# Prompt attention three units ahead in place of two, with more homes for the shares

## The chip, the cores and the metric

The kernel runs on one core of a Trainium2 chip. A core has five engines that run their own instruction lists in order and meet through semaphores: TensorE (PE in the profile, its weight loads PEld), VectorE (DVE), ScalarE (ACT), GpSimd (POOL) and SyncE (SP, which here only starts DMAs). The metric is the device time of one execution in microseconds (us).

## What is computed

One inference step of two layers for a prompt of 512 tokens and 32 sampled tokens (8 sequences of 4). Layer 0 mixes tokens with sparse attention, layer 1 with a gated linear recurrence; each layer then has a convolutional FFN, two layer norms and a per-layer input. All of it is float32. The change touches the prompt's attention of layer 0 alone:

```
s_s = einsum(q, k_sel) * ATTN_SCALE;  p_s = masked_softmax(s_s, s_pos <= q_pos);  o_s = p_s @ v_sel
s_w = einsum(q, k_win) * ATTN_SCALE;  p_w = masked_softmax(s_w, 0 <= dist <= 512); o_w = p_w @ v_win
o   = g0 * o_c + g1 * o_s + g2 * o_w          # o_c: the same over 31 compressed keys
```

With 512 tokens there are eight blocks of 64 and the sixteen best are chosen, so `s_s` runs over all earlier keys, as `s_w` does.

## The kernel before

The kernel streams the weights of all matrices through a ring, splits each operand into a hi part and a lo part (hi is a rounded copy, lo the difference) and adds three products of the parts for each matrix product. The prompt's attention stands between the projections of layer 0 and the attention of the sampled tokens. While it runs, the weight ring HI/LO and the buffer X are idle and hold other things.

The attention goes over 64 **units** u. A unit is one head and one block i of 128 queries; it has two sets of scores (r = 0 for the chosen blocks, r = 1 for the window), each 128 by 128(i+1). Four units with one i make a group; groups alternate, i = 0, 3, 0, 3, ... for units 0 to 31 and i = 1, 2, 1, 2, ... for units 32 to 63. Units with i = 0 or 1 are *narrow* and have one block of transposed shares, the others are *wide* and have two. What is done for a unit, and where (lines of the kernel before):

- PE, `scores(u)` (L1892 to L1894): the scores into a PSUM bank pair, chosen by u mod 2; it waits until the exponentials of u-2 are done (`p_ready`).
- DVE, `neg_max(u)` (L1214): the negated row maxima.
- ACT, `exps(u)` (L799): the exponentials, called **shares** here, from PSUM into the buffer PB, with their row sums. PB has two places, for u mod 2; so `exps(u)` waits until the transposes of u-2 have read them (`pt_done`).
- DVE, `one_over_sum(u)` (L1220): the reciprocals of the sums; it waits for `exps(u)`.
- POOL (L598): the shares times the reciprocal and the gate.
- PE, `trans(u, r, m)` (L1902): transposes of the shares, block m into PSUM bank 4 + m mod 2; it waits until the lo split of block m-2 is done (`pt_dve`).
- ACT, the hi copy of a block (L827) into PTSH, DVE, the lo split (L1089) into PTSL. These buffers have two halves, for even and odd groups.
- PE, `values` (L1950), a quarter of the group before in each step; `cmp_values` (L1936); ACT `out_hi` (L816) and DVE `out_lo` (L1089) for a group's sums.

Step u of the loop stands on each engine as: PE `scores(u+2)`, `trans(u)`, `values`; ACT hi copies of u, `exps(u+2)`; DVE `neg_max(u+2)`, lo splits of u, `one_over_sum(u+2)`. At some steps the compressed keys' own scores, masks, transposes and scales are in between (`cmp_...`). The order on each engine is as written; nothing reorders it.

Of the kernel before, what the change touches and what calls it, by code (L numbers as in the profile page):

```python
# [17 lines left out]
F32 = mybir.dt.float32  # L18
# [4 lines left out]
ACT = mybir.ActivationFunctionType  # L23
AX_X = mybir.AxisListType.X

P = 128
# [91 lines left out]
def build(nc, a, outs):  # L118
    ctx = ExitStack()
    with ctx:  # L120
# [8 lines left out]
        RING_AT = nc.sbuf_base  # L129
# [4 lines left out]
        X_AT = nc.sbuf_base  # L134
# [4 lines left out]
        IDENT, ONES = sb("IDENT", P), sb("ONES", P)  # L139
# [49 lines left out]
                  for name, base in (("SEL1", GH_AT), ("WIN1", GL_AT))]  # L189
        KEPT = [[CACHE[:, 0:4096], CACHE[:, 4096:8192]], CACHE1]  # L190

        def kept(hb, r):

            return KEPT[hb][r].rearrange("p (b n c) -> p b n c", b=4, n=PAGES)
# [111 lines left out]
        def unit(u):  # L306

            i, j0, gg = group(u // 4)
            return i, j0 + u % 4, gg

        def narrow(u):

# [18 lines left out]
        def blocks_done(u):  # L331

            return FIRST_BLOCK[u] + (1 if narrow(u) else 2)

        def scores_of(u, r=None):

            w = P * (unit(u)[0] + 1)
            if narrow(u):
                both = PS[:, 2 * (u % 2), 0:2 * w].rearrange("p (r k) -> p r k", r=2)
            else:  # L340
                both = PS[:, 2 * (u % 2):2 * (u % 2) + 2, 0:w]
            return both if r is None else both[:, r, :]
# [161 lines left out]
        def _(pool):  # L504
# [81 lines left out]

            pool.dma_start(outs["win_old"], a["win_copy"]).then_inc(out_dma, 16)

            P4 = PB.rearrange("p (u r k) -> p u r k", u=2, r=2)
            for u in range(64):  # L590
                i, j, gg = unit(u)
                w = P * (i + 1)
                pool.wait_ge(c_ready, u + 1)
                for r in range(2):
                    pr = P4[:, u % 2, r, 0:w]
                    c = 160 + 2 * (u % 2) + r
                    g0 = 48 * i + 3 * (2 * j + gg) + 1 + r
                    g.tensor_scalar(pr, pr, SMALL[:, c:c + 1], GT[:, g0:g0 + 1], ALU.mult, ALU.mult).then_inc(ps_ready, 1)  # L598

# [56 lines left out]
        def _(act):  # L656
            s = nc.scalar
# [133 lines left out]
            def exps(u):  # L791

                w = P * (unit(u)[0] + 1)
                act.wait_ge(negmax_ready, u + 1)
                if u >= 2:
                    act.wait_ge(pt_done, blocks_done(u - 2))
                for r in range(2):
                    c = 2 * (u % 2) + r
                    ins = s.activation(P4[:, u % 2, r, 0:w], scores_of(u, r), ACT.Exp,  # L799
                                       bias=SMALL[:, 16 + c:17 + c], accum_out=SMALL[:, 64 + c:65 + c])  # L800
                    if r == 0:
                        chain.did(ins)
                ins.then_inc(p_ready, 1)
# [14 lines left out]
            cmp_exp(0)  # L818
            exps(0)
            exps(1)  # L820
            for u in range(64):
                n = u // 4
                if u % 4 == 0 and n >= 2:
                    out_hi(n - 2)
                for m, r in blocks_of(u):
                    act.wait_ge(pt_done, m + 1)
                    s.activation(side_by_side(PTSH[n % 2], u, r), block_of(u, r, m), ACT.Copy).then_inc(pt_act, 1)  # L827
                if u in CMP_TRANS_AT:
                    cmp_hi_part(CMP_TRANS_AT[u])
                if u < 62:  # L830
                    exps(u + 2)
                if u in CMP_MASK_AT:
                    cmp_exp(CMP_MASK_AT[u])
            out_hi(14)
# [247 lines left out]
        def _(dve):  # L1082
# [128 lines left out]
            def neg_max(u):  # L1211
                dve.wait_ge(s_done, u + 1)
                nm = SMALL[:, 16 + 2 * (u % 2):18 + 2 * (u % 2)]
                v.tensor_reduce(nm, scores_of(u), AX_X, ALU.max, negate=True)\  # L1214
                    .then_inc(negmax_ready, 1)

            def one_over_sum(u):

                dve.wait_ge(p_ready, u + 1)
                v.reciprocal(SMALL[:, 160 + 2 * (u % 2):162 + 2 * (u % 2)],  # L1220
                             SMALL[:, 64 + 2 * (u % 2):66 + 2 * (u % 2)]).then_inc(c_ready, 1)

            def cmp_mask(c):

# [45 lines left out]
            cmp_scale(0)  # L1270
            one_over_sum(0)
            one_over_sum(1)
            for u in range(64):
                n = u // 4
                if u % 4 == 0 and n >= 2:
                    out_lo(n - 2)
                if u < 62:
                    neg_max(u + 2)
                for m, r in blocks_of(u):
                    dve.wait_ge(pt_act, m + 1)  # L1280
                    sub_lo(side_by_side(PTSL[n % 2], u, r), block_of(u, r, m), side_by_side(PTSH[n % 2], u, r), pt_dve)
                if u in CMP_TRANS_AT:
                    cmp_lo_part(CMP_TRANS_AT[u])
                if u < 62:
                    one_over_sum(u + 2)
                if u in CMP_MASK_AT:
                    cmp_mask(CMP_MASK_AT[u])
                if u in CMP_SCALE_AT:
                    cmp_scale(CMP_SCALE_AT[u])
# [491 lines left out]
        def _(pe):  # L1781
# [115 lines left out]
            def trans(u, r, m):  # L1897
                for x, rr in enumerate((0, 1) if r is None else (r,)):
                    kts = unit(u)[0] + 1
                    for kt in range(kts):  # L1900
                        at = (x * kts + kt) * P
                        ins = tr(PS[:, 4 + m % 2, at:at + P], P4[:, u % 2, rr, kt * P:(kt + 1) * P], IDENT[:, :])  # L1902
                return ins

            def cmp_scores(c):

                i = CMP_BLOCKS[c]
                for j in range(NJ):
                    for gg in range(2):
                        for x in range(2):  # L1910
                            ins = mm(PS[:, 6 + c % 2, 64 * j + 32 * gg:64 * j + 32 * gg + 32],
                                     QS2[gg][:, j, i * P:(i + 1) * P], KCD[:, x, gg, :], start=x == 0, stop=x == 1)
                ins.then_inc(sc_done, 1)
# [107 lines left out]
            scores(0)  # L2021
            scores(1)
            cmp_scores(1)
            for u in range(64):
                n = u // 4
                if u < 62:
                    scores(u + 2)
                for m, r in blocks_of(u):
                    pe.wait_ge(ps_ready, 2 * u + 2 if r is None else 2 * u + r + 1)
                    if m >= 2:  # L2030
                        pe.wait_ge(pt_dve, m - 1)
                    trans(u, r, m).then_inc(pt_done, 1)
                if u in CMP_TRANS_AT:
                    cmp_trans(CMP_TRANS_AT[u])
                if n:
                    values(n - 1, u % 4)
                if u in CMP_SCORES_AT:
                    pe.wait_ge(ot_lo, n - 1)
                    cmp_scores(CMP_SCORES_AT[u])
                if u % 4 == 3:  # L2040
                    cmp_values(n)
# [248 lines left out]
```

## Time and profile before

| what | before |
|---|---|
| median of 3 runs | 1760.28 us (1758.5 to 1761.78) |
| the profiled execution, its own time | 1756.2 us |
| its span | 1754.6 us, 31439 instructions |
| PE busy | 1630.3 us, 93% of the span |
| PE weight loads | 1585.8 us, 90% |
| DVE, ACT, POOL busy | 998.3 (57%), 716.6 (41%), 303.0 us (17%) |
| DMA | 148.01 MB, mean 84 GB/s |

The busy share of PE is an average over the whole program. The attention of the prompt lies between some 186 and 380 us of the span, a ninth of it; there the shares of busy time of PE, DVE and ACT are nearer to each other than elsewhere. Ends of matmuls are modelled, so the start of the next instruction says more than a matmul's duration.

### The profile page before, as it was taken

To read this page: it belongs to the slowest core of one execution; us is meant where nothing else is said; L and a number is where in the kernel's file an instruction comes from. 1 tells how busy PE (TensorE), PEld (TensorE's weight loads), DVE (VectorE), ACT (ScalarE), POOL (GpSimd) and SP (SyncE) were. 2 spreads that over 40 slices of the span, in tenths; PEclk is the share of its full clock that TensorE was granted. 3 is DMA by queue.
4 is the path that set the end of the run, shared out by engine and by line. 5 is a ranking of instruction groups with operands and counts; after the bars stand their busy time and mean duration, and the time that the engine had idled before them with its cause. 6 is when DMAs were issued, how large, how long until landed. Compare 5 with 4: busy or idle time off the path is not lost. (4 is left out here: it accounts for less than half of the span.)

```text
span 1754.6 us, 31439 instructions
## 1 busy us (share of the span) xinstructions
PE 1630.3 (93%) x12602; PEld 1585.8 (90%) x12602; DVE 998.3 (57%) x1551; ACT 716.6 (41%) x1308; POOL 303.0 (17%) x758
## 2 busy tenths in 40 slices
PE   8998898987998999999998998799899999999986
PEld 8997777866998999999998998799899999999985
DVE  3344476764786435535557595758753454355562
ACT  4444475862444324313334346434442342233341
POOL 4610242440032102102200000001320121021000
PEclk9999699997999999999999999899899999999998
DMA  7744000033212222222231222131222222222211
GB/s 259 134 137 150 1 1 1 1 116 127 74 60 86 89 79 95 86 85 85 86 104 58 90 74 84 54 117 61 73 85 91 78 97 85 85 85 99 81 61 64
DMA packets 39947, 148.01 MB, mean 84 GB/s; under 512 B 6305, under 2 KB 6321, under 8 KB 39361
## 3 DMA queue, kind: packets, MB, share of 16 engines
q1 hardware_dynamic: 33264, 121.26, 21.3%
q0 software_dynamic: 6544, 24.81, 4.2%
q8 instruction: 100, 1.64, 0.4%
q14 instruction: 39, 0.31, 0.1%
HBM read 140.57 MB, written 9.10 MB: 85 GB/s over the span
## 5 line engine op out<-in xcount | busy, mean ns | idle before, releaser
L1805 PE MATMUL PS<-XH,HI 128*128 128x272 f32 (+1 forms) x1936 | 412.4, 295 | 40.7 <-DVE XL L1089 14.1
L1805 PE MATMUL PS<-XH,LO 128*128 128x272 f32 (+1 forms) x1936 | 405.5, 291 | 0.0
L1805 PE MATMUL PS<-XL,HI 128*128 128x272 f32 (+1 forms) x1936 | 404.9, 291 | 0.0
L1805 PEld LDWEIGHTS PS<-XH,HI 128*128 128x128 f32 x1936 | 311.3, 192 | 44.7 <-DVE LO L448 23.4
L442 ACT ACTIVATE HI<-RAW 128x1024 fp32r<-128x1024 f32 x223 | 235.4, 1057 | 283.0 <-PE PS L1805 259.0
L1805 PE MATMUL PS<-GH,HI 128*128 128x272 f32 (+1 forms) x1504 | 320.1, 295 | 23.2 <-DVE LO L448 8.3
L448 DVE TENSOR_TENSOR LO<-RAW,HI 128x1024 fp32r<-128x1024 f32 x223 | 272.3, 1222 | 102.3 <-ACT HI L442 97.0
L1805 PE MATMUL PS<-GH,LO 128*128 128x272 f32 (+1 forms) x1504 | 315.0, 291 | 0.0
L1805 PE MATMUL PS<-GL,HI 128*128 128x272 f32 (+1 forms) x1504 | 314.2, 290 | 0.0
L1805 PEld LDWEIGHTS PS<-XL,HI 128*128 128x128 f32 x1936 | 309.9, 191 | 0.1
L1805 PEld LDWEIGHTS PS<-XH,LO 128*128 128x128 f32 x1936 | 307.9, 191 | 0.0
L1805 PEld LDWEIGHTS PS<-GH,HI 128*128 128x128 f32 x1504 | 241.7, 192 | 27.1 <-DVE GL L1089 10.6
L1805 PEld LDWEIGHTS PS<-GL,HI 128*128 128x128 f32 x1504 | 240.3, 191 | 0.0
L1805 PEld LDWEIGHTS PS<-GH,LO 128*128 128x128 f32 x1504 | 239.7, 191 | 0.0
L1561 DVE SCALAR_TENSOR_TENSOR ARENA<-ARENA,CWS 128x560 f32<-128x560 f32 x96 | 79.0, 823 | 196.0 <-POOL ARENA L632 196.0
L937 ACT ACTIVATE ARENA<-PS,SMALL 128x512 f32<-128x512 f32 x88 | 60.0, 681 | 185.7 <-PE PS L1805 179.8
L629 POOL COPY ARENA<-ARENA 128x2 f32<-128x2 f32 x96 | 20.3, 212 | 647.7 <-ACT ARENA L939 639.5
L1385 DVE SCALAR_TENSOR_TENSOR X<-X,PS 128x544 f32<-128x544 f32 x44 | 31.7, 721 | 148.6 <-PE PS L1805 148.6
L598 POOL TENSOR_SCALAR ARENA<-ARENA,SMALL 128x128 f32<-128x128 f32 (+3 forms) x128 | 76.6, 608 | 165.0 <-DVE SMALL L1220 165.0
L632 POOL TENSOR_SCALAR ARENA<-ARENA,CWS 128x560 f32<-128x560 f32 x96 | 85.8, 893 | 0.0
L1564 DVE SCALAR_TENSOR_TENSOR ARENA<-ARENA,CWS 128x560 f32<-128x560 f32 x96 | 77.1, 803 | 3.4
L799 ACT ACTIVATE ARENA<-PS,SMALL 128x128 f32<-128x128 f32 (+3 forms) x128 | 66.3, 524 | 18.4 <-DVE SMALL L1214 17.8
(359 smaller groups left out, 1962.6 us busy)
## 6 DMA issues: line engine op xcount, KB each, us to landing
RAW<-in_w_stream SPq DMA_DIRECT2D x223, 512.0 KB, 3.3
ARENA<-in_cache_cmp POOLq DMA_DIRECT2D x32, 128.0 KB, 3.0
out_win_old<-in_win_copy POOLq DMA_DIRECT2D x1, 4064.0 KB, 19.2
X<-in_x SPq DMA_DIRECT2D x4, 544.0 KB, 7.1
X<-in_x POOLq DMA_DIRECT2D x1, 2176.0 KB, 9.2
out_y<-X POOLq DMA_DIRECT2D x1, 2176.0 KB, 6.9
ARENA<-in_cache_sel POOLq DMA_DIRECT2D x16, 128.0 KB, 2.9
ARENA<-in_cache_win POOLq DMA_DIRECT2D x4, 512.0 KB, 5.3
```

Source lines behind the costliest of these rows:

```text
L442: nc.scalar.activation(HI[:, s * CH:(s + 1) * CH], RAW[:, (c % RAWS) * CH:(c % RAWS + 1) * CH], ACT.Copy).then_inc(hi_ready, 1)
L448: nc.vector.tensor_tensor(LO[:, s * CH:(s + 1) * CH], RAW[:, (c % RAWS) * CH:(c % RAWS + 1) * CH], HI[:, s * CH:(s + 1) * CH].bitcast(F32) ...
L598: g.tensor_scalar(pr, pr, SMALL[:, c:c + 1], GT[:, g0:g0 + 1], ALU.mult, ALU.mult).then_inc(ps_ready, 1)
L629: g.tensor_copy(CS[:, 144 * t + 18 * f:144 * t + 18 * f + 2], e[:, SEQ:SEQ + 2]).then_inc(pool_chain, 1)
L632: g.tensor_scalar(cv, e[:, 0:UO], CWS[:, 4 * (n % 4):4 * (n % 4) + 1], CWS[:, 4 * (n % 4) + 3:4 * (n % 4) + 4], ALU.mult, ALU.add)\
L799: ins = s.activation(P4[:, u % 2, r, 0:w], scores_of(u, r), ACT.Exp, bias=SMALL[:, 16 + c:17 + c], accum_out=SMALL[:, 64 + c:65 + c])
L937: s.activation(e[:, 2:2 + SEQ].rearrange("p (h t) -> p h t", h=2), src[:, :, 0:HP], ACT.Identity, bias=bias)\
L1385: v.scalar_tensor_tensor(out=halves(X3[:, k, :]), in0=halves(X3[:, k, :]), scalar=scale, in1=banks(o), op0=ALU.mult, op1=ALU.add).then_inc ...
L1561: chain.did(v.scalar_tensor_tensor(out=cv, in0=e[:, 1:1 + UO], scalar=CWS[:, 4 * (n % 4) + 1:4 * (n % 4) + 2], in1=cv, op0=ALU.mult, op1=A ...
L1564: v.scalar_tensor_tensor(out=cv, in0=e[:, 2:2 + UO], scalar=CWS[:, 4 * (n % 4) + 2:4 * (n % 4) + 3], in1=cv, op0=ALU.mult, op1=ALU.add).th ...
L1805: ins = mm(PS[0:rows, b + h, 0:width], w[:, 0:rows], cols(x, x0 + n, h), start=first, stop=last)
```

## The change

The loop runs three units ahead: step u has `scores(u+3)`, `neg_max(u+3)`, `exps(u+3)` and `one_over_sum(u+3)`, and the prologue does unit 2 as well. The shares get places ("homes") beyond the two in PB: for units 0 to 31, two more in parts of PTSH0 and PTSL0 that groups with i = 0 leave idle; for units 40 to 63, two more in parts of PTSH1 and PTSL1 that groups with i = 2 leave idle; for units 32 to 39 PB's two alone. `exps(u)` waits for the transposes of the unit that was last in its home. Row sums and reciprocals have four places in place of two. The scores' PSUM banks and the banks of the transposes are as before.

```diff
+        def shares_at(name, base, col, step):
+            return [nc.alloc_sbuf_tensor_at(f"{name}{r}", [P, 512], F32, offset=base + 4 * (col + step * r))[:, :] for r in range(2)]
+        PB4 = PB.rearrange("p (u r k) -> p u r k", u=2, r=2)
+        P_OF = [[PB4[:, e, r, :] for r in range(2)] for e in range(2)]
+        P_OF += [shares_at("PQ0", RING_AT, 4608, 1024), shares_at("PQ1", RING_AT, 6656, 1024)]
+        P_OF += [shares_at("PQ2", RING_AT, 1536, 2048), shares_at("PQ3", X_AT, 1536, 2048)]
...
+        def home(u):
+            if u < 32:
+                return u % 4
+            return u % 2 if u < 40 or u % 4 < 2 else 2 + u % 4
+        def before_in_home(u):
+            return max([x for x in range(u) if home(x) == home(u)], default=None)
...
                 for r in range(2):
-                    pr = P4[:, u % 2, r, 0:w]
-                    c = 160 + 2 * (u % 2) + r
+                    pr = P_OF[home(u)][r][:, 0:w]
+                    c = 160 + 2 * (u % 4) + r
...
                 act.wait_ge(negmax_ready, u + 1)
-                if u >= 2:
-                    act.wait_ge(pt_done, blocks_done(u - 2))
+                if before_in_home(u) is not None:
+                    act.wait_ge(pt_done, blocks_done(before_in_home(u)))
...
             exps(0)
             exps(1)
+            exps(2)
...
-                if u < 62:
-                    exps(u + 2)
+                if u < 61:
+                    exps(u + 3)
...
             one_over_sum(1)
+            neg_max(2)
+            one_over_sum(2)
...
-                if u < 62:
-                    neg_max(u + 2)
+                if u < 61:
+                    neg_max(u + 3)
...
-                if u < 62:
-                    one_over_sum(u + 2)
+                if u < 61:
+                    one_over_sum(u + 3)
...
             cmp_scores(1)
+            scores(2)
...
-                if u < 62:
-                    scores(u + 2)
+                if u < 61:
+                    scores(u + 3)
```

On ACT, steps 36 to 39 (the first row is the hi output of a group, L816 before and L835 after; PTSH1 rows are hi copies, rows from PS and SMALL are exponentials, 384 wide for units 36 to 39 and 256 for units 40 to 43). Before:

```order
L816 ACTIVATE XH<-PS 64x4x128 [waits pv_done]
L827 ACTIVATE PTSH1_58<-PS 128x3x128 [waits pt_done] x2
L799 ACTIVATE ARENA,SMALL<-PS,SMALL 128x384 [waits pt_done,negmax_ready]
L799 ACTIVATE ARENA,SMALL<-PS,SMALL 128x384
L827 ACTIVATE PTSH1_58<-PS 128x3x128 [waits pt_done] x2
L799 ACTIVATE ARENA,SMALL<-PS,SMALL 128x384 [waits pt_done,negmax_ready]
L799 ACTIVATE ARENA,SMALL<-PS,SMALL 128x384
L827 ACTIVATE PTSH1_58<-PS 128x3x128 [waits pt_done] x2
L799 ACTIVATE ARENA,SMALL<-PS,SMALL 128x256 [waits pt_done,negmax_ready]
```

And after, where PQ2 is a home outside PB:

```order
L835 ACTIVATE XH<-PS 64x4x128 [waits pv_done]
L847 ACTIVATE PTSH1_58<-PS 128x3x128 [waits pt_done] x2
L818 ACTIVATE ARENA,SMALL<-PS,SMALL 128x384 [waits pt_done,negmax_ready]
L818 ACTIVATE ARENA,SMALL<-PS,SMALL 128x384
L847 ACTIVATE PTSH1_58<-PS 128x3x128 [waits pt_done] x2
L818 ACTIVATE ARENA,SMALL<-PS,SMALL 128x256 [waits pt_done,negmax_ready]
L818 ACTIVATE ARENA,SMALL<-PS,SMALL 128x256
L847 ACTIVATE PTSH1_58<-PS 128x3x128 [waits pt_done] x2
L818 ACTIVATE ARENA,SMALL<-PS,SMALL 128x256 [waits pt_done,negmax_ready]
L818 ACTIVATE ARENA,SMALL<-PS,SMALL 128x256
L847 ACTIVATE PTSH1_58<-PS 128x3x128 [waits pt_done] x2
L818 ACTIVATE PQ20_67,SMALL<-PS,SMALL 128x256 [waits negmax_ready]
```

Behind the same hi copies stand the exponentials of one unit later. Those of units 39, 40 and 41 still wait for `pt_done`; those of unit 42, the first in PQ2, do not.

On PE, steps 36 and 37 (KKH and KKL rows are scores, IDENT rows transposes from the shares, PTSH0 and PTSL0 rows values). Before, with the scores of units 38 and 39:

```order
L1892 MATMUL PS<-KKH_49,GH 128x384 [waits p_ready]
L1893 MATMUL PS<-KKL_50,GH 128x384
L1894 MATMUL PS<-DMASK,DIAG 128x128
...
L1902 MATMUL PS<-IDENT,ARENA 128x128 [waits pt_dve,ps_ready]
...
L1950 MATMUL PS<-PTSH0_57,VH_51 128x512 [waits pt_dve]
...
L1892 MATMUL PS<-KKH_49,GH 128x384 [waits p_ready]
```

After, with the scores of units 39 and 40:

```order
L1914 MATMUL PS<-KKH_49,GH 128x384 [waits p_ready]
L1915 MATMUL PS<-KKL_50,GH 128x384
L1916 MATMUL PS<-DMASK,DIAG 128x128
...
L1924 MATMUL PS<-IDENT,ARENA 128x128 [waits pt_dve,ps_ready]
...
L1972 MATMUL PS<-PTSH0_57,VH_51 128x512 [waits pt_dve]
...
L1914 MATMUL PS<-KKH_49,GL 128x512 [waits p_ready]
```

The transposes and the values stand where they stood; the scores between them are those of one unit later, and wait for the same semaphores.

## Rows read from the trace of the kernel before

**Rows 1.** Windows: stretch, length, busy us (instructions) by engine, clock, DMA; groups' sum.

```profile
194.20:222.00 27.80, 21.72 (x103) 18.16 (x104) 18.93 (x38) 16.04 (x47) 8.96 (x15) 0.70 0.00 1
...
299.50:321.70 22.20, 21.32 (x130) 18.27 (x129) 17.95 (x36) 17.07 (x50) 9.58 (x16) 1.00 0.01 2
...
sum 184.70, PE 169.62 PEld 145.78 DVE 133.12 ACT 127.76 POOL 76.25; mean PE 21.20 PEld 18.22 DVE 16.64 ACT 15.97 POOL 9.53
```

**Rows 2.** Waits, 186 to 380 us: waiter, releaser: us, times, longest.

```profile
PE PS L1902 <- DVE PTSL L1089: 10.9, 12, 2.1
PE PS L1902 <- POOL ARENA L598: 0.6, 1, 0.6
PEld PS L1902 <- POOL ARENA L598: 6.4, 13, 1.0
```

**Rows 3.** Timeline near unit 23: start, us, instruction, count, idle before and releaser.

```profile
239.48 0.40 DVE L1214 TENSOR_REDUCE SMALL<-PS 128x2 f32<-128x256 f32 x1
239.93 1.29 DVE L1089 TENSOR_TENSOR PTSL<-PS,PTSH 128x512 fp32r<-128x512 f32 x2
240.77 1.23 PE L1902 MATMUL PS<-IDENT,ARENA 128*128 128x128 f32 x8 [0.55 <-DVE PTSL L1089]
241.31 0.40 DVE L1214 TENSOR_REDUCE SMALL<-PS 128x2 f32<-128x256 f32 x1
...
244.70 0.42 DVE L1214 TENSOR_REDUCE SMALL<-PS 128x2 f32<-128x256 f32 x1
...
246.08 0.41 DVE L1214 TENSOR_REDUCE SMALL<-PS 128x2 f32<-128x256 f32 x1
```

**Rows 4.** Timeline of PE, units 32 to 40.

```profile
301.07 0.63 PE L1902 MATMUL PS<-IDENT,ARENA 128*128 128x128 f32 x4 [0.83 <-DVE PTSL L1089]
...
304.32 0.63 PE L1920 MATMUL PS<-IDENT,ARENA 128*128 128x128 f32 x4
...
306.18 0.34 PE L1892 MATMUL PS<-KKH,GH 128*128 128x384 f32 x1
...
307.05 0.60 PE L1902 MATMUL PS<-IDENT,ARENA 128*128 128x128 f32 x4
...
313.15 0.82 PE L1902 MATMUL PS<-IDENT,ARENA 128*128 128x128 f32 x6
...
322.34 0.60 PE L1902 MATMUL PS<-IDENT,ARENA 128*128 128x128 f32 x4
```

**Rows 5.** Timeline of ACT, units 36 to 40.

```profile
312.20 0.59 ACT L816 ACTIVATE XH<-PS 64x512 fp32r<-64x512 f32 x1
313.68 0.87 ACT L827 ACTIVATE PTSH<-PS 128x384 fp32r<-128x384 f32 x2 [0.89 <-PE PS L1902]
...
316.87 0.58 ACT L799 ACTIVATE ARENA<-PS,SMALL 128x384 f32<-128x384 f32 x1
...
318.92 0.47 ACT L799 ACTIVATE ARENA<-PS,SMALL 128x256 f32<-128x256 f32 x1
```

**Rows 6.** Timeline of DVE, units 36 to 42.

```profile
312.83 0.69 DVE L1089 TENSOR_TENSOR XL<-PS,XH 64x512 fp32r<-64x512 f32 x1 [0.45 <-ACT XH L816]
313.55 0.96 DVE L1214 TENSOR_REDUCE SMALL<-PS 128x2 f32<-128x768 f32 x1
314.54 1.02 DVE L1089 TENSOR_TENSOR PTSL<-PS,PTSH 128x384 fp32r<-128x384 f32 x2
...
318.13 0.17 DVE L1220 RECIPROCAL SMALL<-SMALL 128x2 f32<-128x2 f32 x1 [0.37 <-ACT ARENA L799]
318.22 0.67 DVE L1214 TENSOR_REDUCE SMALL<-PS 128x2 f32<-128x512 f32 x1
318.80 1.01 DVE L1089 TENSOR_TENSOR PTSL<-PS,PTSH 128x384 fp32r<-128x384 f32 x2
319.98 0.17 DVE L1220 RECIPROCAL SMALL<-SMALL 128x2 f32<-128x2 f32 x1 [0.16 <-ACT ARENA L799]
...
323.03 0.67 DVE L1214 TENSOR_REDUCE SMALL<-PS 128x2 f32<-128x512 f32 x1
```

More of the change, by code:

```diff
@@ L587, in _ @@
             pool.dma_start(outs["win_old"], a["win_copy"]).then_inc(out_dma, 16)
-            P4 = PB.rearrange("p (u r k) -> p u r k", u=2, r=2)
             for u in range(64):
@@ L794, in exps @@
                 act.wait_ge(negmax_ready, u + 1)
-                if u >= 2:
-                    act.wait_ge(pt_done, blocks_done(u - 2))
+                if before_in_home(u) is not None:
+                    act.wait_ge(pt_done, blocks_done(before_in_home(u)))
                 for r in range(2):
                     c = 2 * (u % 2) + r
-                    ins = s.activation(P4[:, u % 2, r, 0:w], scores_of(u, r), ACT.Exp,
-                                       bias=SMALL[:, 16 + c:17 + c], accum_out=SMALL[:, 64 + c:65 + c])
+                    at = 64 + 2 * (u % 4) + r
+                    ins = s.activation(P_OF[home(u)][r][:, 0:w], scores_of(u, r), ACT.Exp,
+                                       bias=SMALL[:, 16 + c:17 + c], accum_out=SMALL[:, at:at + 1])
                     if r == 0:
@@ L1219, in one_over_sum @@
                 dve.wait_ge(p_ready, u + 1)
-                v.reciprocal(SMALL[:, 160 + 2 * (u % 2):162 + 2 * (u % 2)],
-                             SMALL[:, 64 + 2 * (u % 2):66 + 2 * (u % 2)]).then_inc(c_ready, 1)
+                at = 2 * (u % 4)
+                v.reciprocal(SMALL[:, 160 + at:162 + at], SMALL[:, 64 + at:66 + at]).then_inc(c_ready, 1)
             def cmp_mask(c):
@@ L1901, in trans @@
                         at = (x * kts + kt) * P
-                        ins = tr(PS[:, 4 + m % 2, at:at + P], P4[:, u % 2, rr, kt * P:(kt + 1) * P], IDENT[:, :])
+                        ins = tr(PS[:, 4 + m % 2, at:at + P], P_OF[home(u)][rr][:, kt * P:(kt + 1) * P], IDENT[:, :])
                 return ins
```

## The prediction

> **What bounds the kernel now.** I read the page first (PE busy nearly everywhere, no DMA limit), then the engines' waits and the timeline between 186 and 380 us. Outside that stretch the change moves nothing. Eight groups of eight units fill 184.7 us of it [rows 1]. In the first half PE stops mainly at the transposes, and the releaser is the lo split on DVE: 10.9 us in 12 waits. Waits for GpSimd's scaled shares are 0.6 us on PE, and 6.4 us on its weight loads, most of which lie beside running matmuls [rows 2]. In the second half PE hardly stops: units 32 to 39 take from 299.5 to 321.7 us, PE busy for 21.32 of 22.2 us at full clock [rows 1].
>
> I call the body of the loop for unit u "step u". In it PE makes later scores, transposes the shares of u into two PSUM banks (one block for a narrow unit, two for a wide one), then multiplies values; ACT copies each block (hi), then takes later exponentials; DVE takes later maxima, splits the blocks (lo), then waits for ACT's exponentials to take reciprocals. A bank is free again only when its lo split is done, and a wide unit uses both. So PE, ACT and DVE are tied together within one step, whatever the distance ahead.
>
> **The change, part by part.**
>
> *One unit more ahead.* No instruction is added or removed inside the groups: every score, maximum, exponential and reciprocal stands one step earlier, so all the sums of work are the same. What it lengthens is the time from a unit's reciprocal to its transposes, in which GpSimd scales. That wait is small (above), and at unit 23, where the weight loads were late as well, the lo split ends PE's wait: it begins at 239.93 with 1.29 us for two blocks, the first is done at 240.58, and PE starts at 240.77, 0.19 us later [rows 3]. I credit nothing for it. What changes is the mix. Where DVE binds, a step with wide exponentials costs the same whatever it splits; a step with wide splits and narrow exponentials takes 1.83 us (239.48 to 241.31), one with both narrow 1.38 us (244.70 to 246.08) [rows 3]. Of eight steps before, four have wide exponentials, two are of the second and two of the third kind; after, four, three and one. That adds up to 0.45 us for each of the four groups of eight in the first half, 1.8 us, or nothing where PE binds. Bounds 0 and 1.8; I take **+1.0 us**.
>
> *The prologue* gains one narrow maximum, exponential and reciprocal ahead of the first transposes, and the loop's end loses one. PE has the same list of work, so 0; it lies within the bounds above.
>
> *The homes.* Units 32 to 39 have two homes only, and units 40 and 41 take those two again. So for the units x from 34 to 41 the exponentials of x wait for the transposes of x-2. Before, this wait was for transposes whose copy stood just ahead of it on ACT; it could never last. Now the exponentials of u+3 stand in step u and wait for the transposes of u+1, which PE makes in step u+1. Behind the waiting exponentials stand, on ACT, the hi copies of u+1 and sometimes the hi output; on DVE, the reciprocal of u+3, then the maximum of u+4 and the lo splits of u+1; on PE, the transposes of u+2, since their banks wait for those splits. That is a closed loop of one turn a step, worked out now.
>
> Pieces, all from [rows 4 to 6]. Second block's transposes to the next ACT instruction: 0.53 (313.15 to 313.68, taken from a first block). Exponentials to reciprocal: wide 316.87 to 318.13, 1.26; narrow 318.92 to 319.98, 1.06. Reciprocal to maximum 0.09. Maximum to split 0.58 (318.22 to 318.80). Two splits 1.01. Split to transposes 0.19. Turns between second-block transposes:
> - unit 36 to 37. Here the hi output (to DVE's output split 312.20 to 312.83, 0.63; on to the maximum, 313.55, 0.72) and a wide maximum (313.55 to 314.54, 0.99) are in the loop: 0.53 + 1.26 + 0.63 + 0.72 + 0.99 + 1.01 + 0.19 = 5.33.
> - 37 to 38: 0.53 + 1.26 + 0.09 + 0.58 + 1.01 + 0.19 = 3.66.
> - 38 to 39, with narrow exponentials: 3.46.
> - 39 to 40, whose one block needs the first split only (0.51): 2.96.
>
> Sum 15.41 us. Before, units 36 to 40 took 313.15 to 322.34, 9.19, less some 0.35 for the first block: 8.84 [rows 4]. Loss **6.6 us**. The lower bound: if copies and splits ran fully beside the exponentials, a turn would be the exponentials and the two lags, 0.53 + 1.26 + 0.19, near 2, and nothing would be lost.
>
> Units 32 to 35 are narrow; their transposes need the split two blocks back, so the loop is looser and PE's values cover it: from a narrow unit's transposes to the next scores 1.86 (304.32 to 306.18), scores 0.87 (306.18 to 307.05) [rows 4], longer than 0.53 + 1.06 or 1.26. One place does not fit: the transposes of the compressed shares behind unit 33 need unit 32's split, which is now at 0.53 + 1.06 + 0.63 + 0.72 + 0.58 + 0.67 (one block; an estimate from 1.01 for two smaller) + 0.19 = 4.38 after unit 32's transposes, against 304.32 - 301.07 = 3.25 before: **+1.1 us**, bounds 0 and 1.6.
>
> *After unit 40* units have four homes again and the wait is gone. But DVE comes out late: the maximum of step 40 stood 0.69 us behind its transposes (322.34 to 323.03) [rows 4, 6]; after, exponentials of unit 42, the hi output, the output split lie between, some 1.9 us. PE, which had no slack worth naming here, loses that once at the next wide units: **+1.2 us**, bounds 0 and 2. In the last two groups PE binds before and after: 0, with -1.0 as the bound (the waits for GpSimd at the end of the loop).
>
> Sum: 1.0 + 6.6 + 1.1 + 1.2 = **+9.9 us**; the work behind the loop starts from its end and moves with it. The profiled execution took 1756.2 us (1766.1 with the change); it lies 4 us below the median of the three runs, 1760.28. Against that the forecast is 1770.2, rounded to 1770.
>
> **Rivals.**
> - *A: faster.* The third unit lifts the GpSimd wait, and the home waits are covered by PE's values. For it: weight loads waited 13 times for GpSimd, 6.4 us [rows 2], and even at unit 23 the scaled shares came barely earlier than the split. Against it: the loop through the two PSUM banks stays. All 6.4 us gone and no loss: 1760.3 - 6.4 = 1754. The Trainium skill, Perfetto Trace Analysis, "Optimization Strategy", speaks for this rival: a gap that repeats on the engine that should be full can mean too few buffers for the next tile. The rows put the gap on the banks' splits; by the rule, the buffers lacking were the shares', and the 6.4 us are its gain.
> - *B: no measurable change.* Half of the home loss (3.3 + 0.5 + 0.6) is hidden since engines overlap more than my turns allow, and half of the GpSimd wait is gained: 4.4 + 1.0 - 3.2 = +2.2, 1762.5.
> - *C: slower still.* In steps 36 to 39 PE would be idle for nearly half of each turn. In the first stretch, with PE busy for 21.72 of 27.80 us, the granted clock was 0.70, a mix of the levels 1.2 and 2.4 GHz; in units 32 to 39 it was 1.00 [rows 1]. If it falls to the lower level through those units and for as many us behind them, the PE-bound work behind (about 4 us of it) doubles: +4, 1774. The Trainium skill, TensorE: Matmul & The Clock Gate, part 1, says that the gate follows how busy PE has been; by it this rival is likely.
> - *D: the change doesn't do what it says.* For units 34 to 41 it does not run three ahead in effect; this is the forecast itself.
>
> **How the numbers follow.** Forecast 0.56 (own range 1765 to 1773), C 0.12, B 0.17, A 0.15. A measurement here tells 0.2%, 3.5 us, from no change. A is faster: 0.15. B lies within: 0.17. The rest is slower: 0.68. The range takes in B and the half of A in which half of the GpSimd wait is gained and every loss is hidden, 1760.3 - 3.2 = 1757; it ends at the top of the bounds, 1760.3 + 1.8 + 6.6 + 1.6 + 2 + 4 = 1776.
>
> **What would show it.** In the changed kernel's trace, ACT's exponentials must show waits for PE's transposes where they showed waits for DVE's maxima, eight times, for units 34 to 41, and for no others. The transposes of units 37, 38 and 39 must follow each other at 3.4 to 5.4 us (before: some 2.3), with PE waiting for the lo split. Groups of eight in the first 32 units must keep their length within 0.5 us, and so must the last two. The group of units 32 to 39 should take some 30 us in place of 22. If that group keeps its 22 us, the step on the homes is wrong; if the first four groups get shorter by over 1 us each, the step on the distance ahead is wrong; if the granted clock of units 36 to 43 is well below 1, rival C is at work.

## The result, and the profile after

The changed kernel takes 1775.4 us (median of 4 runs, 1771.6 to 1779.0) against 1760.0: a ratio of 1.0087, 95% interval 1.0063 to 1.0110, so some 15.3 us slower. 1770 was forecast, 9.9 us slower, in a range of 1757 to 1776.

The profiled run of after took 1779.0 us, the slowest of the four, while that of before took 1756.2, less than the median of its runs. The two traces therefore lie 22.8 us apart, more than the kernels do. The windows of after, cut where the groups of eight begin as in [rows 1], with the same columns (stretch, length, busy us and instructions of PE, its weight loads, DVE, ACT and GpSimd, granted clock, DMA):

```profile
197.66:227.31 29.65, 20.96 (x103) 17.43 (x103) 19.73 (x40) 16.89 (x52) 9.57 (x16) 0.74 0.00 1
227.31:248.69 21.38, 19.51 (x120) 16.57 (x119) 15.00 (x31) 15.76 (x47) 9.58 (x16) 1.00 0.00 1
248.69:272.02 23.33, 20.87 (x121) 18.01 (x119) 15.47 (x31) 15.98 (x48) 9.58 (x16) 0.93 0.00 1
272.02:311.41 39.39, 34.95 (x188) 30.73 (x187) 22.71 (x44) 16.91 (x46) 10.00 (x16) 0.78 0.00 1
311.41:341.52 30.11, 24.20 (x130) 18.74 (x129) 16.03 (x34) 15.37 (x46) 8.49 (x14) 0.94 0.00 1
341.52:361.95 20.43, 19.26 (x120) 16.77 (x119) 16.23 (x34) 16.55 (x51) 10.67 (x18) 1.00 0.01 2
361.95:381.45 19.50, 18.91 (x120) 16.84 (x119) 15.01 (x30) 15.68 (x47) 9.59 (x16) 1.00 0.00 1
sum 202.54, PE 176.75 PEld 150.21 DVE 133.23 ACT 126.86 POOL 76.95; mean PE 22.09 PEld 18.78 DVE 16.65 ACT 15.86 POOL 9.62
```

The group of units 32 to 39 takes 30.11 us where it took 22.20 [rows 1], and DVE and ACT are no busier than before: the engines wait for one another. The first group is longer too (29.65, was 27.80), and in the third and fourth the granted clock is 0.93 and 0.78, where before had 1.00 and 0.90.

The waits of ACT in the attention (waiter, releaser: us, times, longest) have one line that answers to no line of before:

```profile
ACT ARENA L818 <- PE PS L1924: 14.4, 7, 2.9
```

L818 is the exponentials, L1924 the transposes. Three of these seven waits, with ACT's idle time and its releaser in brackets, are those of units 38, 39 and 40:

```profile
327.66 0.58 ACT L818 ACTIVATE ARENA<-PS,SMALL 128x384 f32<-128x384 f32 x1 [1.93 <-PE PS L1924]
...
333.10 0.58 ACT L818 ACTIVATE ARENA<-PS,SMALL 128x384 f32<-128x384 f32 x1 [2.70 <-PE PS L1924]
...
336.88 0.47 ACT L818 ACTIVATE ARENA<-PS,SMALL 128x256 f32<-128x256 f32 x1 [1.78 <-PE PS L1924]
```

In the same stretch DVE takes each reciprocal (L1241) late, behind these exponentials, and the next maximum (L1234) and the lo splits (L1109) stand behind the reciprocal:

```profile
334.37 0.17 DVE L1241 RECIPROCAL SMALL<-SMALL 128x2 f32<-128x2 f32 x1 [2.09 <-ACT ARENA L818]
334.45 0.67 DVE L1234 TENSOR_REDUCE SMALL<-PS 128x2 f32<-128x512 f32 x1
335.04 1.01 DVE L1109 TENSOR_TENSOR PTSL<-PS,PTSH 128x384 fp32r<-128x384 f32 x2
337.93 0.17 DVE L1241 RECIPROCAL SMALL<-SMALL 128x2 f32<-128x2 f32 x1 [1.88 <-ACT ARENA L818]
338.01 0.67 DVE L1234 TENSOR_REDUCE SMALL<-PS 128x2 f32<-128x512 f32 x1
338.60 1.01 DVE L1109 TENSOR_TENSOR PTSL<-PS,PTSH 128x384 fp32r<-128x384 f32 x2
```

And PE's transposes of units 36 to 40, whose banks wait for those splits:

```profile
326.71 0.85 PE L1924 MATMUL PS<-IDENT,ARENA 128*128 128x128 f32 x6
...
331.96 1.04 PE L1924 MATMUL PS<-IDENT,ARENA 128*128 128x128 f32 x6 [2.17 <-DVE PTSL L1109]
...
335.73 1.05 PE L1924 MATMUL PS<-IDENT,ARENA 128*128 128x128 f32 x6
...
339.29 0.98 PE L1924 MATMUL PS<-IDENT,ARENA 128*128 128x128 f32 x6 [0.49 <-POOL ARENA L616]
...
342.79 0.63 PE L1924 MATMUL PS<-IDENT,ARENA 128*128 128x128 f32 x4 [0.50 <-POOL ARENA L616]
```

This is the closed loop of the prediction: turns of 5.25, 3.77, 3.56 and 3.50 us. The bracket at 339.29 names GpSimd's scaling, but a releaser is inferred. The shares of unit 39 (exponentials at 333.10, reciprocal at 334.37) were scaled from 334.63 on, in 1.30 us; the first split of the pair at 338.60 ends near 338.60 + 0.51 = 339.11, and with the 0.19 us that [rows 3] gave from a split to the transposes this is 339.30. The split releases this transposition, as it does the next (342.79).

To put the traces side by side, the following table gives the time from one unit's first transposes on PE to another's, read from the timelines of four kernels. "Two ahead" and "four homes" are the first and the fourth experiment below.

| stretch (units) | before | two ahead, new homes | after | three ahead, four homes |
|---|---|---|---|---|
| scores of 0 to transposes of 0 | 8.9 | 8.9 | 9.5 | 9.5 |
| 0 to 4 | 8.8 | 8.0 | 10.6 | 10.6 |
| 4 to 8 | 18.6 | 18.9 | 18.7 | 18.8 |
| 8 to 16 | 21.2 | 21.2 | 21.4 | 21.4 |
| 16 to 24 | 21.5 | 21.5 | 23.3 | 23.3 |
| 24 to 29 | 20.2 | 20.0 | 20.8 | 20.8 |
| 29 to 30 | 8.7 | 12.9 | 12.7 | 12.7 |
| 30 to 32 | 7.2 | 7.1 | 7.1 | 7.2 |
| 32 to 36 | 12.1 | 12.1 | 13.8 | 12.1 |
| 36 to 40 | 9.2 | 9.2 | 16.1 | 8.8 |
| 40 to 48 | 19.0 | 19.0 | 19.8 | 18.9 |
| 48 to 60 | 29.2 | 29.2 | 29.6 | 29.6 |

Against "two ahead" the changed kernel loses 15.3 us, the sum of the differences in its column: 5.5 us up to unit 32, 9.4 in units 32 to 48 and 0.4 behind. The stretch 29 to 30 is the trap of this case: the profiled run of before went through it in 8.7 us, and every other trace of a kernel without added work on PE took 12.3 to 12.9. Its row, with the columns of the windows above, shows a granted clock of 0.93, where the homes alone have 0.55 (further down):

```profile
285.23:293.91 8.68, 7.11 (x51) 6.39 (x52) 4.84 (x10) 3.79 (x10) 3.03 (x4) 0.93 0.00 1
```

So 4 us of the distance between the two profiles came from one lucky stretch of before. Another 2.6 us lie ahead of the attention (its first scores start at 186.13 and 188.77 us; in the runs below they start anywhere from 182.7 to 189.1).

### The profile page after: what moved, and what is told of

Same layout as the page of the kernel before. It is cut to its first block and busy times, and to the rows that moved or that the text cites. A ratio compares the mean times of both kernels' runs of the same rounds, so it can differ in the third digit from the quotient of the medians.

```text
span 1777.4 us, 31435 instructions
## 1 busy us (share of the span) xinstructions
PE 1640.9 (92%) x12602; PEld 1594.1 (90%) x12602; DVE 997.8 (56%) x1551; ACT 715.2 (40%) x1308; POOL 304.8 (17%) x758
## 3 DMA queue, kind: packets, MB, share of 16 engines
q1 hardware_dynamic: 33264, 121.26, 21.5%
## 5 line engine op out<-in xcount | busy, mean ns | idle before, releaser
L1827 PEld LDWEIGHTS PS<-XH,HI 128*128 128x128 f32 x1936 | 311.8, 192 | 44.2 <-DVE LO L467 23.3
L616 POOL TENSOR_SCALAR ARENA<-ARENA,SMALL 128x256 f32<-128x256 f32 (+3 forms) x72 | 43.1, 608 | 135.8 <-DVE SMALL L1241 135.8
L1109 DVE TENSOR_TENSOR PTSL<-PS,PTSH 128x512 fp32r<-128x512 f32 (+2 forms) x96 | 54.6, 594 | 7.7 <-ACT PTSH L847 7.3
## 6 DMA issues: line engine op xcount, KB each, us to landing
out_win_old<-in_win_copy POOLq DMA_DIRECT2D x1, 4064.0 KB, 18.6
```

The source lines that it names most:

```text
L1109: return v.tensor_tensor(dst, full, hi.bitcast(F32), ALU.subtract).then_inc(s, 1)
L1827: ins = mm(PS[0:rows, b + h, 0:width], w[:, 0:rows], cols(x, x0 + n, h), start=first, stop=last)
```

## The experiments

The theory to be tested had two causes that add: the wait for a home in units 32 to 41, and the order of three ahead in the first half, with the granted clock falling there. The rivals were that the new places cost time, that one of the halves was a chance of the profiled run, and that the wait was not on the path. All runs were timed in five rounds, and their ratios are to the kernel before on the same chip. The first four and the last three experiments ran on one chip, the four between on another; where runs of the two chips, or a run and after, are compared, the difference of the ratios stands beside that of the medians. A unit's homes are the buffers in which its shares (the exponentials) lie until they are transposed.

**The homes alone.**

```diff
+        def ahead(u):
+            return [u + 2] if u < 62 else []
...
-                if u < 61:
-                    exps(u + 3)
+                for x in ahead(u):
+                    exps(x)
```

and likewise for scores, maxima and reciprocals, with a prologue of two units.

> The kernel after with its homes for the shares and its extra columns for sums and reciprocals, but two units ahead as before: prologue of two, step u makes the scores, maximum, exponentials and reciprocal of u+2. Theory (the places cost nothing; what costs is the order of three ahead): 1760 us, within 2 us of before. Rival (the new places in the split shares' buffers make ACT, GpSimd or PE slower): the exponentials and scalings of units with u%4 of 2 or 3 take longer than those of 0 and 1, and the time is 1764 or more.

Measured: 1760.1 us, ratio 1.0008 (0.9998 to 1.0019). ACT's exponentials and GpSimd's scalings, grouped by shape (count, busy us, mean ns, idle before), take the same time in the old place (ARENA) and in the new (PQ):

```profile
L822 ACT ACTIVATE ARENA<-PS,SMALL 128x512 f32<-128x512 f32 x16 | 10.9, 684 | 6.4 <-DVE SMALL L1237 6.4
L822 ACT ACTIVATE PQ<-PS,SMALL 128x512 f32<-128x512 f32 x16 | 10.8, 684 | 4.5 <-DVE SMALL L1237 4.4
```

```profile
L620 POOL TENSOR_SCALAR ARENA<-ARENA,SMALL 128x512 f32<-128x512 f32 x16 | 12.2, 775 | 25.2 <-DVE SMALL L1244 25.2
L620 POOL TENSOR_SCALAR PQ<-PQ,SMALL,ARENA 128x512 f32<-128x512 f32 x16 | 12.2, 772 | 20.3 <-DVE SMALL L1244 20.3
```

The places cost nothing that the interval can tell. This run is the fair partner for the traces below, since its stretch from unit 29 to 30 took the usual 12.9 us.

**Three ahead in the first half only.**

```diff
+        def ahead(u):
+            if u < 31:
+                return [u + 3]
+            return [u + 2] if 31 < u < 62 else []
...
-                if u < 61:
-                    exps(u + 3)
+                for x in ahead(u):
+                    exps(x)
```

> Three units ahead for units up to 33 only: step 31 makes nothing ahead, and from step 32 on each step makes u+2, so no exponentials wait for the transposes of the step behind. Theory by the two traces (first half +9.2 us with the start-up, units 32 to 41 +9.3, the rest nothing; scaled to the medians' 15.4): 1766 to 1768 us, the transposes of units 36 to 40 again 9.2 us apart in place of 16.1. The prediction's own terms for this half: +1.0, 1761. Rival (all of the loss is the home wait, the first half of the profiled run was a chance of the clock): 1760.

Measured: 1768.6 us, 1.0051 (1.0038 to 1.0064): 9.0 us slower than before. Units 36 to 40 are back at 9.2 us. The first half therefore has a loss of its own, larger than the theory's 6 to 8 us and far from the 1.0 of the prediction.

**Three ahead in the second half only**, with a prologue of two units.

```diff
+        def ahead(u):
+            if u < 31:
+                return [u + 2]
+            return [33, 34] if u == 31 else [u + 3] if u < 61 else []
```

> Two units ahead up to step 30, units 33 and 34 both made in step 31, then three ahead to the end with the two homes of the kernel after for units 32 to 41. Theory: only the home waits and what follows them are left: by the prediction's terms 6.6 + 1.1 + 1.2 = 8.9 us, by the two traces 9.3: 1768 to 1770 us, with the transposes of units 36 to 40 some 16 us apart. Rival (the home waits show only because the engines came out of a disturbed first half): under 1764.

Measured: 1769.5 us, 1.0066 (1.0053 to 1.0078), 11.6 us slower. The window from the transposes of unit 36 to those of unit 40, columns as above:

```profile
317.09:334.10 17.01, 12.63 (x57) 9.04 (x55) 7.75 (x18) 8.84 (x28) 4.95 (x9) 0.80 0.00 0
```

The stretch takes 17.0 us after an undisturbed first half. The two halves together, 9.0 + 11.6 us, come to more than the 15.3 of after; these single numbers are uncertain by 2 us each, so they add up only roughly.

**Four homes throughout.** Units 34, 35, 38 and 39 get homes in columns of XH and XL which the outputs reach only at step 56; the rest is as in after.

```diff
             if u < 32:
                 return u % 4
-            return u % 2 if u < 40 or u % 4 < 2 else 2 + u % 4
+            return u % 2 if u % 4 < 2 else u % 4 + (4 if u < 40 else 2)
...
+        def shares_in(name, base):
+            t = nc.alloc_sbuf_tensor_at(name, [P, KT * TOK], F32, offset=base)[:, :].rearrange("p (k t) -> p k t", k=KT)
+            return [t[:, 4:8, c:c + P] for c in (P, HALF)]
...
+        P_OF += [shares_in("PX0", XH_AT), shares_in("PX1", XL_AT)]
```

> The kernel after, three ahead throughout, but units 34, 35, 38 and 39 get two homes of their own, in columns of XH and XL that the outputs reach only at step 56; no exponentials wait for the transposes of the step behind them any more. Theory (the wait is the whole loss of units 32 to 41): as the run with three ahead in the first half only, 1766 to 1768 us, transposes of units 36 to 40 within 1 us of the 9.2 of before. Rival one (the order of three ahead itself costs there, not the wait): still 1773 or more. Rival two (with homes enough, three ahead gains in the second half): 1763 or less.

Measured: 1766.3 us, 1.0035 (1.0023 to 1.0048). The waits of ACT for the transposes of the step behind are gone, and units 36 to 40 run at full clock:

```profile
325.43:334.18 8.75, 8.74 (x56) 7.48 (x55) 7.59 (x17) 7.83 (x25) 4.14 (x8) 1.00 0.01 3
```

With the order of three ahead left as it is and only the wait taken away, the time falls by 1775.4 - 1766.3 = 9.1 us (by the ratios 15.3 - 6.2, the same): the wait is the loss of the second half, not the order. Nor is there a gain to be had: with homes enough, units 40 to 60 take 48.5 us, 0.3 to 0.4 more than with two ahead.

The Trainium skill, Perfetto Trace Analysis, "Optimization Strategy", reads a repeating gap as a possible lack of room for the next tile. For the gap in units 36 to 40 the runs agree: with two more homes the stretch falls from 16.1 to 8.8 us. In the first half the shares had four homes in after too, and PE waits there for DVE's lo splits for 14.5 us in 11 waits in both runs (11.3 in 12 with the homes alone), so there it was not the homes that lacked.

**The wait multiplied.** Two homes for all units from 32 on:

```diff
-            return u % 2 if u < 40 or u % 4 < 2 else 2 + u % 4
+            return u % 2
```

> The suspected cost multiplied: the kernel after, but two homes only for all units from 32 to 63, so that the exponentials of every unit from 34 on wait for the transposes made one step later. Theory (each run of four wide units under that wait takes some 16 us between its first transposes and the next group's, against 8.8 with homes of their own, as units 36 to 40 in the traces of after and of the run with four homes; and 1 to 2 us more per group of eight around it): three more such groups, 3 x 7.3 + 3 x 1 = 25 us above after: 1797 to 1803. Rival (the wait was only once on the path, at the change of homes): under 1782.

Measured: 1797.8 us, 1.0224 (1.0209 to 1.0240), 22 us above after, 24 by the ratios. The line of ACT's waits of above has grown:

```profile
ACT ARENA L822 <- PE PS L1928: 47.7, 26, 3.2
```

Wherever the exponentials wait for the transposes of one step later, a run of wide units costs some 6 to 8 us more (units 44 to 48 take 15.9 us and units 52 to 56 17.0, in after 9.6 and 9.4); the cost was no accident of the change of homes at unit 40.

**Three ahead from unit 8 on, first half only**, with a prologue of two units.

```diff
+        def ahead(u):
+            if u < 7:
+                return [u + 2]
+            if u < 31:
+                return [9, 10] if u == 7 else [u + 3]
+            return [u + 2] if 31 < u < 62 else []
```

> Three ahead in the first half alone, but two ahead through the first group: step 7 makes units 9 and 10, then three ahead up to unit 33, then two. Tells the start-up apart from the rest of the first half. Theory (in the traces three ahead loses 0.6 us up to the first transposes and 2.6 between those of unit 0 and unit 4, where the scores of wide units run at half clock before the narrow units' transposes): 3 us under the run with three ahead in the whole first half, 1765. Rival (the loss is the clock falling at unit 21 and the step at unit 28 alone): no change from that run, 1767 to 1769.

Measured: 1763.8 us, 1.0023 (1.0013 to 1.0033): 4.8 us under the run with three ahead in the whole first half, more than the 3 expected. Windows from the transposes of unit 0 to 4 and of 16 to 24:

```profile
195.08:203.21 8.13, 7.64 (x40) 6.38 (x40) 5.17 (x13) 4.58 (x16) 2.71 (x6) 0.82 0.01 2
...
244.79:266.56 21.77, 19.46 (x120) 16.55 (x119) 15.37 (x30) 16.14 (x47) 9.57 (x16) 1.00 0.00 1
```

The start-up is back at 8.1 us (units 4 to 8 give 1.4 us of it away: 20.2). Units 16 to 24 take 21.8 us at a clock of 1.00, where after took 23.3 at 0.93 with the same order. So the fall of the clock at unit 21 does not always come with three ahead: of the traces with that order and no added matmuls, three show it (after, the first half only, four homes) and two do not (two homes, and this one).

Nor is the start-up one number. From unit 0 to unit 4 the traces that start with three ahead took 10.6 us four times, and 9.6 and 9.7 in the run with two homes and in the one with matmuls in after; those that start with two ahead took 8.0 to 8.8. So three ahead loses 0.8 to 2.7 us there; the 2.6 of the table is near the upper end.

What the start-up costs stands in PE's timeline of after. The scores of a wide unit are made between the transposes of units 0 and 1, at half clock (granted 0.50 from 198.30 to 201.42; 0.63 us for 512 columns, against 0.39 later on):

```profile
198.30 0.63 PE L1924 MATMUL PS<-IDENT,ARENA 128*128 128x128 f32 x2
199.22 0.80 PE L1914 MATMUL PS<-KKH,GH 128*128 128x512 f32 x1 [0.29 <-ACT PQ L818]
199.82 0.63 PE L1915 MATMUL PS<-KKL,GH 128*128 128x512 f32 x1
...
201.42 0.63 PE L1924 MATMUL PS<-IDENT,ARENA 128*128 128x128 f32 x2
```

And the fall at unit 21 in after: a wait of 1.74 us, and behind it values at half clock:

```profile
263.72 1.53 PE L1924 MATMUL PS<-IDENT,ARENA 128*128 128x128 f32 x8 [1.74 <-DVE PTSL L1109]
264.90 0.77 PE L1972 MATMUL PS<-PTSH,VH 128*128 128x512 f32 x1
265.48 0.63 PE L1972 MATMUL PS<-PTSH,VL 128*128 128x512 f32 x1
```

In this run (three ahead from unit 8) the same transposes wait just as long, 1.76 us, and run at full clock behind it:

```profile
259.46 1.23 PE L1929 MATMUL PS<-IDENT,ARENA 128*128 128x128 f32 x8 [1.76 <-DVE PTSL L1116]
```

With two ahead the wait is 0.9 us. So the longer wait alone does not bring the fall.

**PE kept busy in its waits, two ahead.** The matmuls added here go into a PSUM bank that is free at that time, and nothing reads them.

```diff
+            def keep_busy(u, times):
+                if u == 5:
+                    pe.wait_ge(sc_masked, 2)
+                else:
+                    pe.wait_ge(ot_lo, u // 4 - 1)
+                for _ in range(times):
+                    mm(PS[:, 7, :], DIAG[:, :], VH[:, 0:512], start=True, stop=True)
...
+                if u in {5: 5, 29: 5}:
+                    keep_busy(u, {5: 5, 29: 5}[u])
                 for m, r in blocks_of(u):
...
+                if u == 29:
+                    keep_busy(u, 5)
                 if u in CMP_TRANS_AT:
```

> Two ahead throughout (the homes of after), with idle matmuls added where PE waits: five of 128x512 into the free PSUM bank 7 ahead of the transposes of unit 5, of unit 29 and of the compressed shares behind unit 29. They compute nothing that is used. In four of five traces the stretch from unit 29's transposes to unit 30's took 12.6 to 12.9 us, at a granted clock of one half behind these waits; in the fifth, that of before, 8.7. Theory (the fall follows PE's idling there): 8.7 to 9.5 us in this run, and 1755 to 1757. Rival (the clock falls there whatever PE does, or the added matmuls cost what they save): 1760 or more.

Measured: 1755.7 us, 0.9980 (0.9971 to 0.9989): faster than before. The window from unit 29 to 30, first in the run with the homes alone, then here:

```profile
284.81:297.68 12.87, 11.29 (x51) 10.42 (x52) 4.84 (x10) 3.80 (x10) 3.04 (x4) 0.55 0.00 1
```

```profile
280.76:289.20 8.44, 8.03 (x56) 7.01 (x56) 4.61 (x10) 3.80 (x10) 3.05 (x4) 0.96 0.01 3
```

PE does five more instructions in this stretch and is through 4.4 us sooner, at a granted clock of 0.96 in place of 0.55. On the chip of this run the two runs without added matmuls had 0.57 and 0.50 there. Units 4 to 8, behind the matmuls at unit 5, take 17.5 us in place of 18.9.

**The same with three ahead and four homes.** Nine matmuls at unit 5, seven at 21, eight at 29, three before the compressed transposes:

```diff
+                if u in {5: 9, 21: 7, 29: 8}:
+                    keep_busy(u, {5: 9, 21: 7, 29: 8}[u])
...
+                if u == 29:
+                    keep_busy(u, 3)
```

> The run with four homes throughout and three ahead, with idle matmuls into bank 7 in PE's waits at unit 5 (nine), 21 (seven), 29 (eight) and before the compressed transposes behind unit 29 (three). In the traces of three ahead the granted clock falls behind the wait at unit 21 (scores and values there 0.63 to 0.77 in place of 0.39 to 0.48) and at unit 29. Theory (these falls follow PE's idling and are part of what three ahead loses in the first half): from 1766 to 1760 or less, units 16 to 24 in 22.2 us in place of 23.3. Rival (the order alone makes the first half longer): 1764 to 1767.

Measured: 1758.2 us, 0.9997 (0.9987 to 1.0008), 8.1 us under the same kernel without them, 6.7 by the ratios. Units 16 to 24, and 29 to 30:

```profile
247.12:268.90 21.78, 21.10 (x128) 17.74 (x126) 15.37 (x30) 16.09 (x47) 9.57 (x16) 1.00 0.00 1
289.86:297.31 7.45, 7.12 (x55) 6.37 (x54) 3.66 (x9) 3.19 (x9) 2.61 (x4) 1.00 0.01 2
```

Both stretches now run at full clock. Against four homes without them the trace is 5.2 us shorter from unit 29 to 30, 2.1 in units 4 to 8 and 1.5 in units 16 to 24. That the matmuls hold the clock at unit 21 is not shown: two runs on this chip held it without them. Without waits for homes and with the clock held, three ahead stands 2.5 us behind two ahead (1755.7); in its trace the stretch from the first scores to unit 4 is 2.5 us longer.

**The same matmuls in the kernel after**, homes as in after, with the edit of the run above:

> The kernel after, its home waits left in, with the idle matmuls of the run with four homes (nine at unit 5, seven at 21, eight at 29, three before the compressed transposes). Theory (two causes that add: the home waits, and the granted clock falling behind longer waits in the first half): the matmuls take off what they took there, 8 us: 1766 to 1769; what is left above before is the home waits. Rival (the two causes share a part): 1771 or more.

Measured: 1768.1 us, 1.0055 (1.0042 to 1.0068): 7.3 us under after, 5.6 by the ratios. Units 29 to 30, then 36 to 40:

```profile
283.80:291.43 7.63, 7.29 (x54) 6.52 (x53) 3.84 (x9) 3.17 (x9) 2.62 (x4) 0.97 0.01 2
312.70:329.01 16.31, 11.84 (x57) 8.00 (x55) 7.75 (x18) 8.84 (x28) 4.97 (x9) 0.90 0.01 2
```

From unit 29 to 30 the clock's part is gone; the home wait is left, 16.3 us. The two causes add: 1768.1 - 1758.2 = 9.9 us for the homes with the matmuls (10.2 by the ratios), 9.1 without.

**More of them, two ahead.**

```diff
-                if u in {5: 5, 29: 5}:
+                if u in {5: 8, 29: 7}:
...
-                    keep_busy(u, 5)
+                    keep_busy(u, 6)
```

> Two ahead with idle matmuls as in the run before with them, but eight at unit 5, seven at unit 29 and six before the compressed transposes, since with three ahead the larger numbers shortened units 4 to 8 to 16.7 us (17.5 with five) and unit 29 to 30 to 7.4 (8.4). Theory (the waits left hold room for them, and the clock rises sooner): 1753 to 1755.5. Rival (the added matmuls come onto the path): 1756 or more.

Measured: 1756.8 us, 0.9988 (0.9979 to 0.9997). The expectation missed: no gain over the smaller numbers. Units 29 to 30:

```profile
282.34:291.36 9.02, 9.02 (x58) 8.30 (x57) 4.39 (x9) 3.19 (x9) 3.05 (x4) 0.83 0.00 1
```

PE is busy for all of the 9.02 us, and units 24 to 29 take 21.2 us where they took 20.0 with five: the waits are full, and added work is now on the path. The granted clock is lower too, 0.83 in place of 0.96; how much of the longer stretch is work and how much clock is not told apart.

**The control: fifteen of them where PE doesn't wait.**

```diff
+                if u in {38: 15}:
+                    keep_busy(u, {38: 15}[u])
```

> A control: two ahead with the same fifteen idle matmuls, but all of them at unit 38, where PE does not wait and the granted clock is full. Theory (what helped was that PE stayed busy in its waits): the fifteen come on top at some 0.23 us each, 3.5 us: 1762 to 1764. Rival (what helped was something that extra matmuls do anywhere, or the shift of code): under 1760.

Measured: 1762.0 us, 1.0011 (1.0000 to 1.0022), at the lower edge of what was expected. Units 36 to 40:

```profile
314.32:326.56 12.24, 12.24 (x74) 10.68 (x73) 7.92 (x17) 8.09 (x25) 4.35 (x8) 1.00 0.01 2
```

Here they add 12.24 - 9.17 = 3.1 us to the stretch, and unit 29 to 30 takes 12.9 us at 0.60, much as without them. The time rises by less, 1.9 us over the homes alone (0.5 by the ratios, whose intervals overlap); but nothing is gained, where the same fifteen in the waits took 4 to 5 us off. That gain comes from where the matmuls stand.

## Why the prediction was right in part

*The homes* were forecast at 6.6 us for units 36 to 40, from a walk through the loop: 15.41 us in four turns of 5.33, 3.66, 3.46 and 2.96. The trace has 16.08 between the first blocks of units 36 and 40, turns of 5.25, 3.77, 3.56 and 3.50, where before had 9.19: a loss of 6.9 us. The walk counted from second blocks; less the 0.35 us that it took for that, the trace has 15.7 against its 15.41. The compressed transposes behind unit 33 and their neighbours were put at 1.1 with a bound of 1.6, and units 32 to 36 lost 1.7; the lag behind unit 40 was put at 1.2 and units 40 to 48 lost 0.8. Together 8.9 were forecast, 9.4 stand in the traces, and 9.1 to 10.2 in the times of the pairs with and without the homes. That the sum is so near is in part luck: the second term was 0.6 us too small and the third 0.4 too large. (The 1.86 us from a narrow unit's transposes to the next scores was read from the row of the compressed transposes at 304.32; from those of unit 34 it is 308.88 - 307.05 = 1.83, which changes nothing.) Seven waits of ACT for transposes were found, not eight: the exponentials of unit 35 waited for DVE's maximum, which had become later still.

*One unit more ahead* and *the prologue* were the step that failed. They were sized +1.0, bounds 0 and 1.8, and "PE has the same list of work, so 0". By the runs with three ahead and no home wait the first half costs 6.2 to 9.0 us against before (4.8 to 7.6 against the homes alone), and 5.5 in the traces. Two things were missed.

- The sum of the work was taken for the time. At the start PE runs at half clock (0.50 in the rows above) and has nothing hidden under its scores: one more wide unit's scores ahead of the narrow units' transposes cost 0.6 us up to the first transposes and 0.8 to 2.7 up to unit 4. It was to come back in the steps of the wide units, but these wait for the lo splits anyway, so nothing comes back (units 4 to 8: 18.7 against 18.9 us). The prediction had itself said that the wide steps are tied to the banks, and did not draw the consequence that work taken out of them is no gain. The run that starts with two ahead and grows at unit 8 has this start-up back at 8.1 us.
- The clock. Rival C looked for its fall in units 36 to 43 and priced it at 4 us. There it did fall (0.89 in units 36 to 40 of after), and seems to have cost little: the first three turns are those that the walk gave without it, within 0.1 us. No run has this wait at full clock; at 0.80 the stretch took 17.0 us. A price of some 1.5 us came in the first half instead, at unit 21, where the clock fell behind a wait of 1.74 us in after and did not behind waits of 1.75 and 1.76 in two other runs. The Trainium skill, TensorE: Matmul & The Clock Gate, part 1, says that the gate follows how busy PE has lately been; the runs from unit 29 to 30 agree, since matmuls that compute nothing raise the granted clock there from between 0.50 and 0.60 to between 0.83 and 1.00, on either chip. Only the profiled run of before had 0.93 without them.

The tests that were named: the group of units 32 to 39 "some 30 us" took 30.11; the last two groups kept their length (19.50 and 18.75 us, were 19.40 and 18.80); the first four did not keep theirs within 0.5 us, only the second did. None got shorter, so rival A has nothing for it: the weight loads' waits for GpSimd did fall, from 6.4 us to 3.4, and the time did not.

*The range.* 1775.4 lies 0.6 us below its end, above the forecast's own 1765 to 1773, and next to rival C's 1774. That is luck: the end was reached only with C's 4 us for the clock in units 36 to 43 and behind, and the missing time came from the first half.

*The profile it stood on.* The prediction took its sum on the profiled run of before, 4 us below the median, and carried the difference over as a constant. The runs show what it was: in that execution the clock held from unit 29 to 30, and in all other profiled ones without matmuls added there it did not.

What stays open: why the clock falls at unit 21 in some kernels of the same order and not in others. The wait ahead of it is the same in all five. The start of the attention differs by 2 to 3 us between them, and the two that kept the clock ran on one chip, two of the three that lost it on the other (for after the chip is not on record); no run here ties the fall to either. So the 1.5 us at unit 21 are not surely a cost of the order.

## What to carry to other kernels

When a step that waits is moved one step earlier, look at what stands behind the waiter on its own queue and walk the loop with the durations of the trace: here that gave the loss of the second half to within half a microsecond. A unit of work moved ahead costs nothing only where it leaves a step that it bound; out of a step that waits for something else it comes back nowhere. Before a sum is made on one profiled execution, compare its time with the runs: if it is off, find the stretch that is different, as it may be one whose clock was lucky.

## What the hardware showed

Idle matmuls in a wait can pay for themselves: with fifteen of them in three waits the kernel with two ahead took 1755.7 us against 1759.1 of before, ratio 0.9980 (0.9971 to 0.9989), the lowest median here. The same fifteen at a place without a wait cost 3.1 us in the trace. With twenty-one of them in the waits nothing more is gained (1756.8 us).
